# GpSimd takes the weight remainders at the norms before and after the last attention

### Which function is being tuned?

```python
def _layer_norm(x, g, b, eps):
    mu = jnp.mean(x, -1, keepdims=True)
    var = jnp.mean(jnp.square(x - mu), -1, keepdims=True)
    return (x - mu) * lax.rsqrt(var + eps) * g + b

# layer 2: ... then its MLP, then norm 6 of the kernel
x = _layer_norm(ALPHA * x + jnp.square(jax.nn.relu(x @ w1)) @ w2, g, b, LN_EPS)
v = x @ w_v; q = x @ w_q; k = x @ w_k            # 1024 x 1024 each, norm 6 feeds them
o = (softmax(q1 k1 + bias) - lam * softmax(q2 k2 + bias)) @ v
# norm 7 of the kernel, which feeds the last MLP
x = _layer_norm(ALPHA * x + rms(o) @ w_o, g, b, LN_EPS)
x = _layer_norm(ALPHA * x + jnp.square(jax.nn.relu(x @ w1)) @ w2, g, b, LN_EPS)
```

### Which lines change?

The remainders of the two tiles `da_v0` and `up3_0` are made by GpSimd instead of VectorE, four subtractions of 128x1024 for each tile. They count on a semaphore of their own, `pool_split`, and TensorE waits on it for these two tiles; for all later tiles its waits on `weights_split` count what VectorE alone has made. VectorE's norms 6 and 7 run without subtractions for the following tile. GpSimd's loads of the rows for the norms 7 and 8 stand behind the subtractions.

```diff
--- before.py
+++ after.py
@@ -46,11 +46,13 @@
 
 
 QUARTERS = {"nsa_w1": 0, "rw_lora": 0, "rw_k0": 0}
-SPLIT_AT, HIGH_SLOT, PAIR_BEFORE = {}, {}, {}
+POOL_TILES = ["da_v0", "up3_0"]
+SPLIT_AT, LOW_AT, HIGH_SLOT, PAIR_BEFORE = {}, {}, {}, {}
 _n, _order = 0, []
 for _name in TILE_ORDER:
     if QUARTERS.get(_name, 4):
         SPLIT_AT[_name] = _n
+        LOW_AT[_name] = _n - 4 * sum(_t in _order for _t in POOL_TILES)
         HIGH_SLOT[_name] = len(_order) % 2
         PAIR_BEFORE[_name] = _order[-2] if len(_order) > 1 else None
         _n += QUARTERS.get(_name, 4)
@@ -473,7 +475,10 @@
 
             def quarter_in(name, quarter):
 
-                pe.wait_ge(weights_split, SPLIT_AT[name] + quarter + 1)
+                if name in POOL_TILES:
+                    pe.wait_ge(sig("pool_split"), 4 * POOL_TILES.index(name) + quarter + 1)
+                else:
+                    pe.wait_ge(weights_split, LOW_AT[name] + quarter + 1)
 
             def acts_in(norm, k):
 
@@ -2641,7 +2646,7 @@
             split("rw_o1", [1, 2, 3])
             norm(5, "up2_0")
             mlp(2, None)
-            norm(6, "da_v0")
+            norm(6)
 
 
             split("da_v1")
@@ -2722,7 +2727,7 @@
             out_low(6)
             out_low(7)
             split("da_o1", [3])
-            norm(7, "up3_0")
+            norm(7)
             mlp(3, None)
             norm(8)
 
@@ -2807,7 +2812,18 @@
 
             src = bass.AP(tv_dram.tensor, 1, [[1, P], [384, 8], [1, T]])
             pool.dma_start(da_bias, src).then_inc(sig("bias_in"), 16)
+            def split(name):
+
+                n = TILE_AT[name]
+                for quarter in range(4):
+                    pool.wait_ge(weights_high, SPLIT_AT[name] + quarter + 1)
+                    f = slice(1024 * quarter, 1024 * quarter + 1024)
+                    G.tensor_tensor(low[:, n % RING, f], ring[:, n % RING, f],
+                                    high[:, HIGH_SLOT[name], f].bitcast(f32), ALU.subtract).then_inc(sig("pool_split"), 1)
+
+            split("da_v0")
             next_rows(7)
+            split("up3_0")
             next_rows(8)
```

### Where does the old version spend its time?

One profiled execution on the slowest core, in us unless ns is written; L12 is line 12 of the kernel. 1 busy time (PEld: TensorE's weight loads), 2 busy tenths in 40 slices (PEclk: granted clock), 3 DMA queues, 4 the chain that ended last, 5 costly groups with the idle time before them and its releaser, 6 DMA issues.

```text
span 1303.2 us, 23675 instructions
## 1 busy us (share of the span) xinstructions
PE 1272.9 (98%) x10059; PEld 1101.9 (85%) x10059; DVE 894.3 (69%) x1467; ACT 679.4 (52%) x1228; POOL 84.2 (6%) x103
## 2 busy tenths in 40 slices
PE   8999999999999999999999999999999999999997
PEld 6978888889967888888898997888897987788886
DVE  6886666674585666666998848666668366766676
ACT  6875444463484454544673534444545477445452
POOL 3000500000061000000001600000000000000000
PEclk9999999999999999999999999999999999999999
DMA  9445454444411555543353003555555441455550
GB/s 350 157 185 201 185 191 185 188 181 158 167 66 65 215 193 193 187 188 144 132 193 131 4 26 111 224 194 194 194 194 190 175 161 71 180 194 194 194 194 33
DMA packets 17496, 214.45 MB, mean 165 GB/s; under 512 B 1960, under 2 KB 2128, under 8 KB 4720
## 3 DMA queue, kind: packets, MB, share of 16 engines
q1 hardware_dynamic: 15888, 205.43, 41.8%
q0 software_dynamic: 1504, 7.52, 1.5%
HBM read 211.87 MB, written 1.06 MB: 163 GB/s over the span
## 4 chain that ended last, share of the span: by engine, by line
PE 82%; DVE 9%; ACT 7%; DMA 1%; issue 1%; SPq 0%; DVEq 0%; ACTq 0%
PE psum L696 25%; PE psum L670 14%; PE psum L676 7%; PE psum L486 4%; PE psum L487 4%; PE psum L488 4%; DVE w_low L2000 3%; ACT w_high L1447 2%; PE psum L1058 1%; PE psum L1202 1%; PE psum L585 1%; PE psum L1249 1%; PE psum L581 1%; DMA ring<-weights 1%; PE psum L577 1%; PE psum L1377 1%
## 5 line engine op out<-in xcount | busy, mean ns | idle before, releaser
L2000 DVE TENSOR_TENSOR w_low<-ring,w_high 128x1024 fp32r<-128x1024 f32 x372 | 443.2, 1227 | 193.4 <-ACT w_high L1447 193.4
L1447 ACT ACTIVATE w_high<-ring 128x1024 fp32r<-128x1024 f32 x372 | 372.8, 1048 | 134.0 <-PE psum L696 105.5
L696 PE MATMUL psum<-w_high,up_split 128*128 128x512 f32 x1024 | 287.6, 391 | 0.8 <-DVE up_split L2155 0.8
L696 PEld LDWEIGHTS psum<-w_high,up_split 128*128 128x128 f32 x1024 | 190.3, 188 | 40.5 <-issue 2.7
L670 PE MATMUL psum<-act_split,w_high 128*128 128x512 f32 x768 | 191.6, 391 | 0.0
L696 PE MATMUL psum<-w_low,up_split 128*128 128x512 f32 x512 | 163.2, 390 | 0.0
L670 PEld LDWEIGHTS psum<-act_split,w_high 128*128 128x128 f32 x768 | 139.6, 189 | 26.0
L1548 ACT ACTIVATE up_split<-work 128x256 fp32r<-128x256 f32 x112 | 46.8, 418 | 159.4 <-DVE work L2148 148.8
L486 PE MATMUL psum<-act_split,w_high 128*128 128x256 f32 x448 | 129.5, 289 | 0.1
L487 PE MATMUL psum<-act_split,w_high 128*128 128x256 f32 x448 | 126.7, 283 | 0.0
L488 PE MATMUL psum<-act_split,w_low 128*128 128x256 f32 x448 | 126.6, 283 | 0.0
(11 more groups left out here) (361 smaller groups left out, 1882.0 us busy)
## 6 DMA issues: line engine op xcount, KB each, us to landing
ring<-weights SPq DMA_DIRECT2D x95, 2048.0 KB, 7.5
work<-rows POOLq DMA_DIRECT2D x4, 1024.0 KB, 5.0
ring<-weights SPq DMA_DIRECT2D x4, 512.0 KB, 8.5
work<-rows POOLq DMA_DIRECT2D x4, 512.0 KB, 5.4
x<-x_in SPq DMA_DIRECT2D x2, 512.0 KB, 4.6
work<-t_bias POOLq DMA_DIRECT2D x1, 1024.0 KB, 8.1
out<-x SPq DMA_DIRECT2D x4, 256.0 KB, 2.1
con<-consts SPq DMA_DIRECT2D x1, 576.0 KB, 21.5
```

The lines of the kernel that those rows point to most:

```text
L696: last = mm(bank(acc[(th, n)]), up_split[:, m, a, P * th:P * th + P], w[:, f], start=start and i == 0, stop=stop and i == len(pairs) - 1, ...
L1447: A(high[:, HIGH_SLOT[name], f], ring[:, n % RING, f], ACT.Copy).then_inc(weights_high, 1)
L2000: V.tensor_tensor(low[:, n % RING, f], ring[:, n % RING, f], high[:, HIGH_SLOT[name], f].bitcast(f32), ALU.subtract).then_inc(weights_spli ...
```

### How fast was the old version?

| | |
|---|---|
| time, median of 3 runs | 1306.3 us (1305.62 to 1308.9) |
| profiled execution, its own time | 1305.0 us |
| span of the profiled execution | 1303.2 us |
| TensorE matmul busy | 1272.9 us, 98% |
| VectorE busy | 894.3 us, 69% |
| ScalarE busy | 679.4 us, 52% |
| GpSimd busy | 84.2 us, 6% |
| chain that ended last | PE 82%, DVE 9%, ACT 7%, DMA 1% |
| remainder of a quarter on VectorE (L2000) | 372 times, 1227 ns each |
| high part of a quarter on ScalarE (L1447) | 372 times, 1048 ns each |

### What did the forecast say?

The prediction took TensorE, 98% busy, to bound the kernel, so only its gaps from VectorE's norm work could be won: 2.04 us in norm 6 plus 0.65 us in norm 7, 2.7 us, giving 1303.6 us (range 1301.3 to 1306.8).

### Faster or slower?

The kernel now needs 0.57% more time.

The change made the kernel slower: 1311.98 us median of 7 runs (1311.19 to 1319.31) against 1306.37 us of 7 runs before (1305.15 to 1309.53). The ratio is 1.0057, 95% interval 1.0038 to 1.0075. The profiled execution had a span of 1310.2 us.

A forecast was written before the change was run, and what follows sets the result against it.

The forecast's parts named there:

- The gaps that freeing VectorE would close: TensorE's waits around norms 6 and 7 vanish without VectorE's subtractions: 2.04 us plus 0.65 us, 2.7 us in all.
- the same two places: Before the low-activation product and the second token half's transposes: 0.27 and 1.77 us in norm 6, 0.32 and 0.33 in norm 7.
- the two meant: Norm 6 subtractions between the first half's apply and the second half's last add, about 1.1 us each; removal gains about 2.2 us.
- GpSimd in time for TensorE: GpSimd's norm 6 remainders, 2.2 us a quarter, 8.7 us a tile, end by about 992, before TensorE's use at about 995.5.
- The rest of the norm unchanged: Beyond the 2.7 us, the rest of the norms waits for TensorE; GpSimd's work is off the path unless slowed much.
- The rival: GpSimd and VectorE disturb each other: tile 22 us, last quarter late 3 us (norm 6), about 5 (norm 7); 1314 us; slower: 0.12.

### Why was the prediction wrong?

The main cause of the measured outcome: while GpSimd subtracts, reading two tensors from SBUF, VectorE's norm passes, which read two tensors from SBUF as well, stand still until GpSimd's instruction has ended. Five passes of the two norms took 1.3 to 2.8 us instead of 0.75, together 8.5 us more; they lie on the path to TensorE's next transposes, which then waited 4.08 us in norm 6, where there was no such gap before, and 6.72 instead of 2.18 us in norm 7. Each stretched pass ended 0.54 or 0.55 us behind the end of one of GpSimd's subtractions. With GpSimd clearing the same memory instead of reading and subtracting, the longest pass was 0.754 us and the kernel took 1302.75 us, ratio 0.9963 (0.9946 to 0.9979), against 1.0057 (1.0038 to 1.0075) for the change.

**The gaps that freeing VectorE would close: right in place, somewhat small in size.** The prediction summed four waits of TensorE, before the second half's transposes and before one product with the low activations in each norm, 2.04 us in norm 6 and 0.65 us in norm 7, and forecast 2.7 us. These waits did vanish, from the trace of the change and from that of the kernel in which GpSimd only writes. In the latter the time was 3.4 us below that of the kernel before (1302.75 against 1306.1 us), or 0.37% (0.21 to 0.54%), with 2.7 us at the edge of that interval. A bracket understates a pause a little: around the wait of 0.27 us, the step from one group of eight products to the next took 2.24 us before and 1.81 with the clears, 0.43 us less. Two details of the reading were off without moving the sum: the 0.27 us stood in the first token half and the 0.32 us in the second, so they were not "the same two places", and of the two subtractions shown for norm 6 the one at 983.36 stood ahead of the first half's apply; the two meant started at 989.52 and 991.98.

**GpSimd in time for TensorE: right.** The prediction estimated 8.7 us for a tile; the tiles took 9.87 us (norm 6) and 10.24 us (norm 7), and no product on TensorE waited for it.

**The rest of the norm unchanged: this step failed.** The prediction took 2.7 us off VectorE's path and left the length of every other VectorE instruction as it was ("That work is off the path unless it slows down much"). GpSimd was off the path; the harm went the other way, to VectorE, which was on it. The effect of GpSimd's subtractions on the length of VectorE's passes, a term that it put at nothing, measured 8.5 us. Less the 3.4 us saved with the clears, that is 5.1 us; the change cost 5.6 us, and the rest fits TensorE's lower clock behind the longer pauses, which was not tried by itself. That 8.5 less the forecast 2.7 makes 5.8 us and so comes as near is in part luck.

**The rival: the right neighbours, the wrong victim.** The prediction did name a disturbance between the two engines, from the slowest earlier GpSimd product of 2.77 us where most took 1.09, and gave a slower kernel a chance of 0.12. But it priced it as GpSimd being late for TensorE, 1314 us, and left out what VectorE did beside that slow row. That 1314 lies near the measured 1312 us is luck: GpSimd was not late. The timelines of the kernel before had the answer, at 725 to 737 us, VectorE first and then GpSimd:

```profile
725.91 2.81 DVE L2587 TENSOR_TENSOR work<-work 128x2048 f32<-128x2048 f32 x1
728.64 2.11 DVE L2000 TENSOR_TENSOR w_low<-ring,w_high 128x1024 fp32r<-128x1024 f32 x1
730.67 0.41 DVE L2579 TENSOR_TENSOR work<-work,psum 128x256 f32<-128x256 f32 x1
...
734.91 1.18 DVE L2000 TENSOR_TENSOR w_low<-ring,w_high 128x1024 fp32r<-128x1024 f32 x1
...
726.90 2.77 POOL L2800 TENSOR_TENSOR work<-work,con 128x512 f32<-128x512 f32 x1 [0.33 <-PE psum L1058]
...
734.87 2.18 POOL L2800 TENSOR_TENSOR work<-work,con 128x512 f32<-128x512 f32 x1
```

The slow product of 2.77 us ends at 729.67, 0.95 us behind VectorE's operation on two SBUF tensors (728.72). VectorE's next one, a subtraction of two SBUF tensors at 728.64, took 2.11 us where the mean over 372 of them is 1.23, and ended 1.08 us behind that product. At 734.91 the turn fell the other way, although GpSimd's record starts 0.04 us earlier: the subtraction took 1.18 us, and GpSimd's product 2.18 instead of 1.09. The operation with one operand in PSUM, at 730.67, has its usual 0.4 us. This is the same picture as in the change, there to be read beforehand.

The Trainium skill, page "SBUF — State Buffer", section "Who interferes with whom", states the rule: "A DVE instruction with two SBUF inputs contends with a GpSimd instruction that reads SBUF", and not with one that only writes. The same page of the Trainium skill, section "SBUF: two separate sides", adds that the one that starts first holds the shared pair of ports for its whole instruction and that the other fully blocks. The traces here agree: adds with one PSUM operand kept 0.69 us beside GpSimd, passes with two SBUF operands ended 0.54 or 0.55 us behind GpSimd's instruction, clears did not touch them, and shorter GpSimd instructions (512 and 256 columns) cut the longest pass to 1.83 and 1.22 us. Whether a GpSimd instruction with a single SBUF input does the same, no run here shows.

### What carries over to other kernels?

Before work moves to GpSimd, list the VectorE instructions that will run beside it and how many tensors each reads from SBUF: here those with two were held for up to a whole GpSimd instruction that reads SBUF, and on the path their delay counted in full (8.5 us of it in a time 9.2 us longer than with GpSimd only writing). An engine that is idle for 94% of the span is not free for that; in this case its clears, which read nothing from SBUF, held up no pass, and its subtractions did not hold up VectorE's adds with one operand in PSUM. Where it has to stand beside such instructions, short GpSimd instructions bound each delay: here 256 columns instead of 1024 took the time from 1311.98 to 1305.71 us, though that is still no better than leaving the work on VectorE.

### What did the runs show of the hardware that was not expected?

- The busy time of an engine holds the time in which its instruction stands still: VectorE's busy share of the span hardly moved (69 to 68%) while 8.9 us of its work was taken away, because 8.5 us of blocking came in as busy. With GpSimd only writing, the same work made 885.7 us in place of 894.9.
- With short pieces more of the passes meet GpSimd, and each is held for less: with pieces of 512 and 256 columns instead of 1024 each stretched pass took at most 1.83 and 1.22 us. GpSimd's tile grew beside norm 6 from 9.87 to 11.33 and 12.94 us; most of the growth with 256 columns is the price of cutting, as the shortest subtraction of 1024, 512 and 256 columns takes 2.38, 1.26 and 0.73 us, which is 9.5, 10.1 and 11.6 us a tile.
- A clear of 128x1024 fp32 on GpSimd takes 0.95 us (945 to 960 ns in 24 of them) against 2.4 us for the subtraction of two tensors.
